# Long cores of a hybrid decoder step: tokens as stationary operand, rounded weights as moving operand

**Profiler page.** The page is one execution under the profiler, slowest core; times in us unless marked ns, Lnnn a source line. Parts: engine busy times, 40 slices in busy tenths (PEclk is TensorE's granted clock), DMA queues, the critical chain, the costliest instruction groups (busy, mean ns, idle before and its releaser), DMA issues.

```text
span 540.5 us, 8874 instructions; the slowest of 8 cores (506.6 to 540.5 us)
## 1 busy us (share of the span) xinstructions
PE 520.7 (96%) x3832; PEld 491.1 (91%) x3832; DVE 217.0 (40%) x499; ACT 128.8 (24%) x226; POOL 1.3 (0%) x10
## 2 busy tenths in 40 slices
PE   5899989999999999999999999999999999999993
PEld 4889879998889888888999999999999999999993
DVE  2346963997778622500133223445343310000033
ACT  2237956761114011511131010143001200000010
POOL 0000000000000000000000000000000000000000
PEclk9999989999999999999999999999999999999998
DMA  7999500071000400300299757576898888998601
GB/s 233 303 365 346 203 1 0 1 243 70 1 0 1 157 0 1 125 32 0 72 400 400 251 204 240 195 267 202 314 317 300 308 293 267 316 300 305 162 2 44
DMA packets 20508, 97.80 MB, mean 181 GB/s; under 512 B 1860, under 2 KB 8908, under 8 KB 9584
## 3 DMA queue, kind: packets, MB, share of 16 engines
q1 hardware_dynamic: 20464, 97.18, 52.3%
HBM read 95.53 MB, written 1.64 MB: 180 GB/s over the span
## 4 chain that ended last, share of the span: by engine, by line
PE 89%; DMA 4%; DVE 4%; SPq 1%; issue 0%; ACT 0%; DVEq 0%
PE ps L534 38%; PE ps L542 9%; PE ps L540 9%; PE ps L541 9%; PE ps L821 8%; PE ps L799 5%; DMA w_raw_late<-in_wts 4%; PE ps L834 3%; PE ps L685 1%; PE ps L672 1%; PE ps L660 1%; DVE w_lo_late L1118 1%; DVE xh_lo_late L1121 1%; DVE dec_late L1118 1%; PE ps L746 1%; PE ps L652 1%
## 5 line engine op out<-in xcount | busy, mean ns | idle before, releaser
L534 PE MATMUL ps<-ho_late,w_raw_late 128*128 128x128 f32 (+2 forms) x896 | 105.6, 277 | 1.0 <-DMA w_raw_late<-in_wts 1.0
L534 PEld LDWEIGHTS ps<-ho_late,w_raw_late 128*128 128x128 f32 x896 | 103.3, 191 | 2.8 <-DMA w_raw_late<-in_wts 1.4
L540 PE MATMUL ps<-w_hi_late,xh_hi_late 128*128 128x512 f32 x168 | 66.8, 398 | 0.0
L542 PE MATMUL ps<-w_hi_late,xh_lo_late 128*128 128x512 f32 x168 | 65.6, 390 | 0.0
L541 PE MATMUL ps<-w_lo_late,xh_hi_late 128*128 128x512 f32 x168 | 65.5, 390 | 0.0
L534 PE MATMUL ps<-ho_late,w_more_late 128*128 128x128 f32 x384 | 44.8, 275 | 0.0
L534 PEld LDWEIGHTS ps<-ho_late,w_more_late 128*128 128x128 f32 x384 | 43.9, 192 | 0.1
L1118 DVE TENSOR_TENSOR u_t_late<-ps,ur_late 128x256 f32<-128x256 f32 x16 | 6.8, 424 | 83.6 <-ACT ur_late L911 83.5
L542 PEld LDWEIGHTS ps<-w_hi_late,xh_lo_late 128*128 128x128 f32 x168 | 31.5, 188 | 6.7
L541 PEld LDWEIGHTS ps<-w_lo_late,xh_hi_late 128*128 128x128 f32 x168 | 31.6, 188 | 6.1
L540 PEld LDWEIGHTS ps<-w_hi_late,xh_hi_late 128*128 128x128 f32 x168 | 31.6, 188 | 6.0
(11 more groups left out here) (281 smaller groups left out, 670.6 us busy)
## 6 DMA issues: line engine op xcount, KB each, us to landing
w_raw_late<-in_wts SPq DMA_DIRECT2D x49, 1024.0 KB, 6.2
w_more_late<-in_wts SPq DMA_DIRECT2D x36, 1024.0 KB, 6.2
xh_raw_late<-in_x_hist SPq DMA_DIRECT2D x4, 896.0 KB, 12.6
w_raw_late<-in_wts SPq DMA_DIRECT2D x4, 256.0 KB, 5.7
xo_late<-in_x_own SPq DMA_DIRECT2D x2, 318.0 KB, 4.2
x_late<-in_x_own SPq DMA_DIRECT2D x1, 512.0 KB, 8.1
out_y<-x_late SPq DMA_DIRECT2D x2, 192.0 KB
out_conf<-e_d_late SPq DMA_DIRECT2D x1, 316.0 KB
```

The costliest lines, as they stand in the source:

```text
L534: mm = pe.matmul(bank(JOB[it])[:, x * n:(x + 1) * n], w[:, k, x * P:(x + 1) * P], src[:, k, 0:n], start=k == 0, stop=k == nk - 1)
L540: pe.matmul(out, lh, rh, start=first, stop=False)
L542: return pe.matmul(out, ll, rh, start=False, stop=last)
```

**Old kernel.**

| | before |
|---|---|
| time, median of 3 runs | 541.11 us (540.27 to 543.41) |
| profiled execution, its own time | 542.27 us |
| span of its slowest core (core 3) | 540.5 us |
| spans of the odd cores | 537.9 to 540.5 us |
| spans of the even cores | 506.6 to 509.1 us |
| TensorE busy, core 3 | 520.7 us (96%) |
| VectorE / ScalarE / GpSimd busy, core 3 | 217.0 / 128.8 / 1.3 us |
| moved by DMA, core 3 | 97.80 MB |

**Reference program.**

```python
proj = rms_norm(x) @ w_in          # 10760 columns
qa, fa, ia, ga, qb, kb, vb, ob, igb, fgb, bc, cc, xc, ad, gd, gates = split(proj)
o_a = head_rms_norm(hgrn2_recurrence(silu(qa), 1 - f, ia, log f)) * silu(ga)   # f from fa
o_b = sigmoid(ob) * head_rms_norm(mlstm_recurrence(qb, kb, vb, igb, fgb))
o_c = bc * causal_depthwise_conv(cc * xc)                 # width 3
o_d = silu(layer_norm(causal_depthwise_conv(ad * sigmoid(gd))))   # width 31
merged = sum_n sigmoid(gates[n]) * (o_n @ w_branch[n])    # 4 branches of 512 -> 1024
x = x + merged @ w_out
x = x + square(relu(rms_norm(x) @ w_up)) @ w_down         # d_ff 4096
y = rms_norm(x) * norm_final
```

**Modification.** Only the plan of the late cores changes; the early cores keep theirs. In the late cores:

- The own tokens of `ia` and `vb` are computed as an eighth tile of the history stage (`own_tile`), from the rounded weights that are there already, with tokens in partitions. `qa` and the eight levels of HGRN2's scores move from behind the history stage into it.
- After the history stage the units of ga, ob, gt, br, out and down ("wide" units, 48 of the 66 left) are computed with 128 tokens as stationary operand and 512 weight columns as moving operand, in three float32r products per block of 128 input features. qb and up stay as they were.
- ScalarE rounds each such unit (`split_w`, 128 x 2048) into one of 4 `wh` slots; VectorE makes the remainder, and GpSimd makes that of every third unit. The remainder overwrites the raw unit.
- The recurrences end with tokens in partitions: norms are row sums instead of matmuls with ones, and `o_a`, `o_b`, `merged` and `x1` are turned by TensorE before the next product. GpSimd also adds up `merged`.
- `y` leaves the late cores with tokens in partitions; weights are packed on the host per kind of core.

The diff, cut to its core; comments name the engine whose program a part belongs to:

```diff
+def wide_tail(units, items):
...
+    def split(n):
+        if n < len(parts):
+            items.append(("split_w", first + n))
+    for p, step in enumerate(("l_cols", "l_decay")):
+        split(p)
+        units.append(("qb", p))
+        items.extend([("unit", len(units) - 1), (step,)])
+    split(2)
+    for n, (key, i, count) in enumerate(parts):
+        split(n + 3)
+        units.append((key[0] + "_w",) + key[1:] + (i,))
+        items.append(("wide", key, i, count, first + n))
+        items.extend(after.get((key, i), []))
...
+    for j in range(2, FF // 256):
+        items.extend([("unit", at["up", j]), ("split_w", at["down_w", j]), ("u_split", j)])
+        if j < FF // 256 - 2:
+            items.append(("down_w", j - 2, at["down_w", j - 2], (0, 1)))
...
+    SHARED = [n for n in WIDE.values() if n % 3 == 2]
...
+            def wide(it):                      # TensorE
+                _, key, i, count, u = it
+                job, n = it[0:2], WIDE[u]
+                if i == 0:
+                    wait_bank(job)
+                wait_rest(pe, n)
...
+                w_h, w_l = wide_halves(u, 4)
+                for k in range(4):
+                    mm = product(bank(JOB[job]), hi[:, 4 * i + k, :], lo[:, 4 * i + k, :], w_h[:, k, :], w_l[:, k, :],
+                                 i == 0 and k == 0, i == count - 1 and k == 3)
+                mm.then_inc(sem("wide_done"), 1)
...
+                elif kind == "own_tile":       # TensorE
+                    g = ("fa", "ia", "kb", "vb").index(it[1])
+                    wait_bank(it)
+                    pe.wait_ge(sem("own_lo"), 1)
+                    for k in range(KT):
+                        pe.wait_ge(sem("w_lo_done"), 8 * g + 2 * (k // 2) + 2)
+                        mm = product(bank(JOB[it]), ho_hi[:, k, :], ho_lo[:, k, :], w_hi[:, k, :], w_lo[:, k, :], k == 0,
+                                     k == KT - 1)
+                    done(it, mm)
...
+                elif kind == "split_w":        # ScalarE
+                    u = it[1]
+                    n = WIDE[u]
...
+                    act.wait_ge(sem(f"w_in{PLACE[u]}"), 16 * LOADS[u])
+                    if n >= WIDE_SLOTS:
+                        act.wait_ge(sem("wide_done"), n - WIDE_SLOTS + 1)
+                    copy(wh[:, n % WIDE_SLOTS, :], raw(u)).then_inc(sem("wide_hi"), 1)
...
+            for it in ITEMS:                   # GpSimd
+                if it[0] == "wide" and it[1][0] == "br" and BR_JOBS.index(it[1][1:]) >= 2:
+                    add_merged(BR_JOBS.index(it[1][1:]))
+                elif it[0] == "split_w" and WIDE[it[1]] in SHARED:
+                    u, n = it[1], WIDE[it[1]]
+                    pool.wait_ge(sem("wide_hi"), n + 1)
+                    pool.tensor_tensor(rest_of(u), raw(u), wh[:, n % WIDE_SLOTS, :].bitcast(F32), ALU.subtract) \
+                        .then_inc(sem("rest_pool"), 1)
...
+                elif kind == "split_w":        # VectorE
+                    u = it[1]
+                    n = WIDE[u]
+                    if n in SHARED:
+                        continue
+                    dve.wait_ge(sem("wide_hi"), n + 1)
+                    tt(rest_of(u), raw(u), wh[:, n % WIDE_SLOTS, :].bitcast(F32), ALU.subtract) \
+                        .then_inc(sem("rest_dve"), 1)
```

More of the change, by code:

```diff
@@ L111, in constants @@
     return np.ascontiguousarray(con), rows
+def wide_tail(units, items):
+    keys = [(("ga",), 2), (("ob",), 2)] + [(("gt", n, half), 2) for n in BR_ORDER for half in range(2)]
+    keys += [(("br", n, half), 1) for n, half in BR_JOBS] + [(("out", half), 2) for half in range(2)]
+    parts = [(key, i, n) for key, n in keys for i in range(n)]
+    c, d, a, b = BR_ORDER
+    after = {(("ga",), 0): [("l_turn_kb",)], (("ga",), 1): [("l_score",)], (("ob",), 0): [("l_state_b",)],
+             (("ob",), 1): [("l_out_a",)], (("gt", c, 0), 0): [("l_turn_ka",)], (("gt", c, 0), 1): [("l_out_b",)],
+             (("gt", c, 1), 0): [("l_state_a",)], (("gt", d, 0), 0): [("l_norm",)], (("gt", d, 0), 1): [("l_turn", 0)],
+             (("gt", d, 1), 0): [("l_turn", 1)], (("gt", a, 0), 0): [("l_split", c)], (("gt", a, 0), 1): [("l_split", d)],
+             (("br", a, 1), 0): [("turn_m", 0)], (("out", 0), 0): [("turn_m", 1)], (("out", 1), 0): [("turn_x", 0)]}
+    first = len(units) + 2
+    def split(n):
[11 more added lines that the diff above has]
+        items.extend(after.get((key, i), []))
+    base = len(units)
+    order = [("up", 0), ("up", 1), ("down_w", 0), ("down_w", 1)]
+    order += [(name, j) for j in range(2, FF // 256) for name in ("up", "down_w")]
+    units.extend(order)
+    at = {x: base + n for n, x in enumerate(order)}
+    items.extend([("up_a", 0), ("turn_x", 1), ("up_a", 1), ("up_b", 0), ("split_w", at["down_w", 0]), ("u_split", 0),
+                  ("up_b", 1), ("split_w", at["down_w", 1]), ("u_split", 1)])
+    for j in range(2, FF // 256):
+        items.extend([("unit", at["up", j]), ("split_w", at["down_w", j]), ("u_split", j)])
+        if j < FF // 256 - 2:
+            items.append(("down_w", j - 2, at["down_w", j - 2], (0, 1)))
+    for half in range(2):
+        items.extend([("down_w", j, at["down_w", j], (half,)) for j in range(FF // 256 - 4, FF // 256)])
+        items.append(("x2", half))
+    items.append(("finish",))
 def plan(v):
@@ L157, in plan @@
             items.append(("split", g + 1))
-        unit(name, 0)
-        unit(name, 1)
+        if v.ns or name == "kb":
+            unit(name, 0)
+            unit(name, 1)
+        else:
+            units.extend([(name, 0), (name, 1)])
+        if not v.ns and name == "vb":
+            items += [("a_start",)]
         for t in range(v.nh):
             items.append(("tile", name, t))
+            if not v.ns and name == "vb":
+                items.append(("a_level", t))
             if name == "ia":
@@ L171, in plan @@
             items += norm.get((name, t), [])
+            if not v.ns and (name, t) == ("ia", 3):
+                items.append(("own_split",))
+        if not v.ns and name != "kb":
+            items.append(("own_tile", name))
+        if not v.ns and name == "kb":
+            unit("qa", 0)
+            unit("qa", 1)
+        if not v.ns and name == "vb":
+            items.append(("a_level", 7))
         if name != "kb":
@@ L216, with place @@
 N_UNSCALED = 3
[L217 to L225, removed]
-        return u % SLOTS
[L227 to L234, removed]
+def place(u, tail):
+    if u < tail:
+        return u % SLOTS
+    j = (u - tail) % (SLOTS + EXTRA)
+    return (tail + j) % SLOTS if j < SLOTS else j
 def program(nc, a, o, v, sem, ps):
@@ L241, in program, with job_of @@
     YD, YC = ED - HALO, EC - (CC - 1)
-    ITEMS = plan(v)[1]
-    JOB = {it: n for n, it in enumerate([it for it in ITEMS if it[0] in JOB_KINDS])}
-    SIDE = {it: n for n, it in enumerate([it for it in ITEMS if it[0] in SIDE_KINDS])}
-    HIST_LAST = [JOB["fa_hist", FT - 1, 1]] + [JOB["tile", x, NH - 1] for x in ("ia", "kb", "vb")]
+    UNITS, ITEMS = plan(v)
+    NU = len(UNITS)
+    UNIT_AT = {x: n for n, x in enumerate(UNITS)}
+    TAIL = UNIT_AT["qa" if ns else "qb", 0]
+    PLACE = [place(u, TAIL) for u in range(NU)]
+    BEFORE = [max([w for w in range(u) if PLACE[w] == PLACE[u]], default=None) for u in range(NU)]
+    LOADS = [PLACE[:u + 1].count(PLACE[u]) for u in range(NU)]
+    HIST_UNITS = {UNIT_AT[name, p]: g for g, name in enumerate(("fa", "ia", "kb", "vb")) for p in (0, 1)}
+    def job_of(it):
+        if it[0] == "wide":
+            return it[0:2]
+        if it[0] in ("up_a", "up_b"):
+            return "unit", UNIT_AT["up", it[1]]
+        return it if it[0] in JOB_KINDS else None
+    jobs = list(dict.fromkeys(j for j in map(job_of, ITEMS) if j))
+    JOB = {j: n for n, j in enumerate(jobs)}
+    DONE = {j: n for n, j in enumerate([j for j in jobs if j[0] != "wide"])}
+    SIDE = {it: n for n, it in enumerate([it for it in ITEMS if it[0] in SIDE_KINDS])}
+    WIDE = {u: n for n, u in enumerate([it[1] for it in ITEMS if it[0] == "split_w"])}
+    SHARED = [n for n in WIDE.values() if n % 3 == 2]
+    WIDE_LAST = {it[1]: WIDE[it[4]] for it in ITEMS if it[0] == "wide"}
+    HIST_LAST = [DONE["fa_hist", FT - 1, 1]] + [DONE["tile", x, NH - 1] for x in ("ia", "kb", "vb")]
+    if not ns:
+        HIST_LAST[1] = DONE["own_tile", "ia"]
     def unit_job(u):
@@ L266, in program @@
         fA = sb(top, "fA", [P, H, T])
-        vA = sb(top, "vA", [P, H, T])
         kB = sb(top, "kB", [P, H, T])
-        vB = sb(top, "vB", [P, H, T])
+        if ns:
+            vA, vB = [sb(top, n, [P, H, T]) for n in ("vA", "vB")]
+        else:
+            vO, vbO = sb(top, "vO", [P, H, P]), sb(top, "vbO", [P, H, P + 2])
+            ho_hi, ho_lo = [sb(top, n, [P, KT, P], F32R) for n in ("ho_hi", "ho_lo")]
         s_st = sb(top, "s_st", [P, H, P])
@@ L277, in program @@
         e_c = sb(top, "e_c", [P, FT, EC])
+        with ExitStack() as st:
```

(69 more changed lines are left out.)

519 lines of the change are left out of this document (434 added, 85 removed).

**Estimate beforehand.** Transfers were to bound the odd cores' tail (487 us; 485 to 500 us with about 10 us added), so the even cores decide: 509 us plus 1 to 2 us over the span and 1 us for neighbouring transfers, 512 us, range 506 to 526.

**Outcome.** The edit cost 2.2% of the run time.

| | before | changed |
|---|---|---|
| time, median of 4 runs | 541.44 us (540.27 to 543.41) | 553.3 us (550.17 to 556.88) |
| ratio to before | | 1.0217, 95% interval 1.0148 to 1.0287 |
| spans of the odd cores | 537.9 to 540.5 us | 547.2 to 551.0 us |
| spans of the even cores | 506.6 to 509.1 us | 505.6 to 508.2 us |
| TensorE busy, core 3 | 520.7 us | 493.1 us |

What follows compares the result with a forecast made beforehand.

Steps and rivals of the forecast that it cites:

- both fit inside 3.4 us: Tail of the odd cores: rounding costs ScalarE and VectorE about 2.0 to 2.7 us per unit, VectorE doing two of three.
- I add about 10 us for it and for the new turns: Odd cores: allowance of about 10 us for GpSimd's subtraction, which had no profile row, and the new turns.
- TensorE's own gain: Odd cores' tail: 48 of 66 units turn wide and save about 1.16 us each, 56 us.
- The forecast of 480 us for TensorE alone: Odd cores: counting only TensorE's work, they would end near 480 us.
- the pace of the transfers: Odd cores' tail: 69 MB for 66 units at 307 GB/s take 225 us after 262 us, ending at 487 us.
- The strongest way to a slower kernel: Odd cores' tail: GpSimd needs over 15 us per remainder, TensorE waits, VectorE slows; near 550 us; slower by over 0.5%: 0.04.

**Why the prediction was wrong.**

**The main cause.** The change made the kernel slower because GpSimd and VectorE exclude each other on SBUF operands, and the change gave GpSimd a third of the remainders (what is left of a weight after rounding) and the additions to merged. With every remainder and the additions to merged on VectorE, so that GpSimd did nothing in the tail, the kernel took 525.67 us, 0.9715 of the time before, and the odd cores fell from 547 to 551 us to 516 to 524 us. When GpSimd was then given as many subtractions as before, on data that nobody reads, the odd cores went back to 549 to 552 us. Nothing waits for that work, ScalarE's busy time did not change, and VectorE's remainder went from 2.28 to 2.76 us in the median: it acts by holding VectorE off. VectorE had 37 us more work there than in the changed kernel, so this shows that the exclusion is enough for such a loss. How much of the changed kernel's own loss comes instead from waiting for GpSimd's slower results stays open; TensorE's direct waits for them were 8.7 us.

**The step that failed.** The forecast took GpSimd as a third engine that adds its rate to VectorE's: ScalarE's rounding and VectorE's two units of three "both fit inside 3.4 us", and "I add about 10 us for it and for the new turns". But the two engines make one server for this work: 16 remainders of 4.5 us and 32 of 2.29 us are 72 + 73 = 145 us, where VectorE alone needs 48 x 2.29 = 110 us. Handing a third of the work over made the sum longer by 35 us, and the short VectorE instructions on SBUF data that came right behind a remainder of GpSimd lasted 4.5 us, 128x8 as well as 128x256. That sum alone does not fill the 267 us behind the history stage; it hurts in the stages with little slack. The measured price of GpSimd in the tail (all that comes after the history stage) is 27 to 31 us on the odd cores (547 to 551 less 516 to 524 us, slowest and fastest core), not 10 us. On core 3 it is 14.8 us in the gates (97.4 against 82.6 us), 9.6 us in br and out (51.6 against 42.0 us) and 7.5 us in the MLP (110.4 against 102.9 us).

**How it reached the end.** TensorE got the remainders and the turned tiles late and was idle for 33 us between 284 and 543 us (259 less 226 busy). Behind its three longest waits there (5.6, 4.9 and 4.9 us) 512-column products came 0.43 us apart instead of 0.23 us; in the window 343 to 347 us, behind the longest, the granted clock stood at 0.50, which is 1.2 GHz. In the changed kernel the mean clock of the gates stage was 0.91, without remainders 1.00.

**TensorE's own gain was forecast too large as well.** A wide unit, one computed with 512 moving columns in 12 products, was put at 2.4 us, from 201 records in 40 us. That stretch mixed 154 products of 512 columns with 47 of 128 or 129; the products alone start 0.228 us apart, 2.73 us a unit, and 48 units cost 16 us more. The history stage got about 6 us of new waits (17.5 us of idleness up to 284 us against 11.4 us up to 265 us before), the largest 4.2 us for VectorE's decay and 2.8 us for remainders of the history's weights; it is argued, not tested, that the narrow units of ia had covered them. The forecast of 480 us for TensorE alone plus 16 and 6 us is 502 us, and with all remainders left out the odd cores took 502 to 506 us. That the two meet is in part luck: in br and out the DMA engines were busy throughout there, which this sum does not count. With this alone the kernel would still have ended on the even cores (507 us).

**The remainder on VectorE is not free.** The forecast let it fit beside the products. Between no remainders and all of them on VectorE the odd cores differ by 14 to 18 us (502 to 506 against 516 to 524 us). On core 3 it shows where nearly all units are wide: 7.5 us in the gates and 5.6 us in br and out, against 1.3 us in the MLP, where narrow units of up stand between the wide ones.

**The transfers did not set the pace.** The forecast let the tail run at the pace of the transfers, 307 GB/s. With the remainders left out the core moved 341 GB/s in the gates and 392 GB/s in br and out; in the changed kernel it moved 279 and 251 GB/s. A slot is free for the next transfer once TensorE has used it, so the lower rate follows the slower products; this is argued, not tested. Of these stages only br and out without remainders had the DMA engines fully busy. The windows (gates, br and out, MLP of the changed kernel, then gates, br and out without remainders) give busy time and records of TensorE, weight loads, VectorE, ScalarE and GpSimd, then the granted clock, the DMA share and GB/s:

```profile
284.00:382.00 98.00, 81.73 (x387) 65.99 (x386) 71.39 (x63) 59.26 (x52) 39.03 (x8) 0.91 0.76 279
382.00:433.00 51.00, 39.33 (x157) 30.63 (x156) 29.35 (x18) 19.41 (x14) 29.23 (x9) 0.90 0.70 251
433.00:543.00 110.00, 104.96 (x708) 95.57 (x707) 62.12 (x48) 42.77 (x54) 27.19 (x6) 0.97 0.71 248
```

```profile
284.00:360.00 76.00, 74.45 (x392) 61.56 (x391) 18.68 (x49) 59.26 (x52) 0.10 (x1) 1.00 0.92 341
360.00:396.00 36.00, 34.49 (x155) 27.72 (x154) 8.30 (x12) 19.25 (x14) 7.76 (x6) 1.00 1.00 392
```

**What was right.** Only the odd cores changed, and the even cores stayed at 506 to 508 us beside their neighbours' new traffic. In the MLP, with up narrow and down wide, the gain is there: 101.6 to 102.9 us with GpSimd out of the way against 114.5 us before. The strongest way to a slower kernel was named rightly in its kind, "GpSimd needs over 15 us for its remainder ... while VectorE slows beside it", but GpSimd needed 4.5 us, and VectorE did not slow, it stood still. Nor does its sum come out: 30 waits of 4 us on top of 487 us are 607 us and not 550 us, and GpSimd makes only 16 remainders; 16 waits of 4 us would give 551 us, past the time before without any further bubble. The forecast gave all slower outcomes a chance of 0.04. With no row for GpSimd's subtraction, and none that showed the two engines side by side, that was too sure.

**What to carry to other kernels.**

Here GpSimd was no extra capacity for additions and subtractions on SBUF data while VectorE did the like. Count the two as one server for such work, at GpSimd's slower rate for what it takes (4.5 us against 2.3 us for 128x2048), until a run shows otherwise. Before handing it a share, look in the trace for short VectorE instructions that last as long as a GpSimd instruction; a dummy load that nobody waits for measures the price of the exclusion directly. Cutting GpSimd's instruction into four pieces freed the short instructions of VectorE (1.48 us at most instead of 4.57 us), but the odd cores still took 551 to 556 us.

A pace read from records in a busy stretch holds for a shape only if the stretch holds that shape alone; take it from consecutive starts.

**What the runs showed of the hardware that was not expected.**

- While a GpSimd subtraction on SBUF runs, a VectorE instruction with two SBUF inputs, and a tensor_scalar of 128x8 on SBUF, end only after it (0.42 us became 4.57 us). A 128x512 VectorE subtraction with one input in PSUM ran beside it in its usual 0.69 us. It holds per instruction and both ways: GpSimd's 128x512 took 1.26 us alone and up to 3.3 us beside VectorE.
- GpSimd's float32 subtraction of 128x2048 took 4.53 us, VectorE's 2.27 us.
- After a wait of 5.6 us TensorE's granted clock was at 0.50, its level of 1.2 GHz, and the 512-column products of the next 4 us lasted 0.63 instead of 0.39 us. "TensorE: Matmul & The Clock Gate" of the Trainium skill, section "HAM oscillation — how this bites in real kernels", tells of idle stretches between bursts of matmuls that bring the slow clock back. By that rule the trace agrees: core 3's mean clock fell from 0.994 to 0.955 with its waits.
